# Relative-bias products in the dense format, three of them at the first boundary, and the new norm's reciprocal ahead at every boundary

**Trace summary.** The page is one execution under the profiler, slowest core; times in us unless marked ns, Lnnn a source line. Parts: engine busy times, 40 slices in busy tenths (PEclk is TensorE's granted clock), DMA queues, the critical chain, the costliest instruction groups (busy, mean ns, idle before and its releaser), DMA issues.

```text
span 1654.1 us, 35020 instructions
## 1 busy us (share of the span) xinstructions
PE 1591.9 (96%) x14201; PEld 1494.9 (90%) x14201; DVE 1104.8 (67%) x2260; ACT 941.5 (57%) x1980; POOL 346.6 (21%) x409
## 2 busy tenths in 40 slices
PE   7998999998999999999999999999999999999998
PEld 6977987898889999897999999888999988899998
DVE  4775686566488865665689974766766566676664
ACT  6752664455256654445566764547676554567754
POOL 4231222233123322000313420201201210031010
PEclk9987896899799999899889999999999999999999
DMA  6320221134255555252336665544444655454452
GB/s 204 116 79 3 87 82 52 34 110 148 82 168 187 172 176 166 72 183 90 115 126 206 190 218 185 174 142 158 145 145 150 198 172 178 152 158 140 149 168 89
DMA packets 64977, 230.41 MB, mean 139 GB/s; under 512 B 7313, under 2 KB 9489, under 8 KB 64817
## 3 DMA queue, kind: packets, MB, share of 16 engines
q1 hardware_dynamic: 59792, 217.67, 41.2%
q0 software_dynamic: 4160, 8.98, 1.9%
q10 hardware_dynamic: 864, 1.52, 0.2%
HBM read 222.91 MB, written 5.24 MB: 138 GB/s over the span
## 4 chain that ended last, share of the span: by engine, by line
PE 76%; DVE 13%; ACT 5%; issue 4%; POOL 1%; DMA 1%; ACTq 0%; SPq 0%; DVEq 0%; POOLq 0%
PE ps L615 74%; DVE splitL L2259 4%; DVE arena L2267 3%; PE ps L619 2%; ACT splitH L1668 2%; ACT arena L1673 1%; DVE mixT L2264 1%; DVE arena L2264 1%; ACT sq L1673 1%; ACT L1673 1%; DVE arena L2275 1%; DMA ring<-wst 1%; POOL sq L3082 1%; ACT arenaR L1673 0%; DVE mixT L2267 0%
## 5 line engine op out<-in xcount | busy, mean ns | idle before, releaser
L2259 DVE TENSOR_TENSOR splitL<-ring,splitH 128x512 fp32r<-128x512 f32 x767 | 562.8, 763 | 245.9 <-ACT splitH L1668 237.2
L615 PE MATMUL ps<-aH,splitH 128*128 128x256 f32 (+2 forms) x2232 | 663.7, 298 | 14.5 <-DVE arena L2275 5.8
L615 PE MATMUL ps<-aH,splitL 128*128 128x256 f32 (+2 forms) x2232 | 643.0, 289 | 0.0
L615 PE MATMUL ps<-aL,splitH 128*128 128x256 f32 (+2 forms) x2232 | 628.0, 287 | 0.0
L1668 ACT ACTIVATE splitH<-ring 128x512 fp32r<-128x512 f32 x824 | 479.4, 623 | 134.4 <-PE ps L615 122.9
L615 PEld LDWEIGHTS ps<-aH,splitH 128*128 128x128 f32 x2232 | 432.3, 194 | 33.4 <-issue 15.8
L615 PEld LDWEIGHTS ps<-aH,splitL 128*128 128x128 f32 x2232 | 432.7, 194 | 0.0
L615 PEld LDWEIGHTS ps<-aL,splitH 128*128 128x128 f32 x2232 | 422.6, 192 | 0.4
L615 PE MATMUL ps<-arenaR,splitH 128*128 128x256 f32 (+2 forms) x1856 | 350.6, 289 | 8.6 <-DVE arenaR L2264 6.2
L615 PEld LDWEIGHTS ps<-arenaR,splitH 128*128 128x128 f32 x1856 | 292.9, 192 | 10.3 <-issue 6.4
L615 PE MATMUL ps<-arenaR,splitL 128*128 128x256 f32 (+2 forms) x928 | 265.3, 286 | 0.0
(11 more groups left out here) (207 smaller groups left out, 1272.0 us busy)
## 6 DMA issues: line engine op xcount, KB each, us to landing
ring<-wst SPq DMA_DIRECT2D x412, 512.0 KB, 3.8
mem_scratch<-arenaR POOLq DMA_DIRECT2D x16, 128.0 KB, 4.1
arenaR<-mem_scratch POOLq DMA_DIRECT2D x4, 512.0 KB, 8.6
rel_scratch<-arena POOLq DMA_DIRECT2D x8, 255.5 KB, 4.4
arena<-x SPq DMA_DIRECT2D x2, 512.0 KB, 4.9
arena<-mem POOLq DMA_DIRECT2D x2, 512.0 KB, 4.2
arena<-rel_scratch POOLq DMA_DIRECT2D x1, 1024.0 KB, 9.0
out<-arena ACTq DMA_DIRECT2D x4, 256.0 KB, 2.0
```

Source lines behind the costliest of these rows:

```text
L615: return pe.matmul(out, lhsT, rhs, start=start, stop=stop)
L2259: dve.tensor_tensor(lo, raw, hi.bitcast(F32), ALU.subtract).then_inc(*inc(("lo_dve", q)))
```

**Timings so far.**

| what | us |
|---|---|
| median of 3 runs (lowest to highest) | 1655.83 (1654.34 to 1656.16) |
| the profiled execution's own time | 1656.0 |
| its span in the profile | 1654.1 |
| TensorE busy in the span | 1591.9 (96%) |
| VectorE busy | 1104.8 (67%) |
| ScalarE busy | 941.5 (57%) |
| GpSimd busy | 346.6 (21%) |

**Task.**

```python
hs = hs + keep * rms_norm(mix, norm_w[i, 1])
f = conv_ffn(rms_norm(hs, norm_w[i, 2]), ffn_w_up[i], ffn_conv_w[i], ffn_conv_b[i], ffn_w_down[i])
hs = hs + keep * rms_norm(f, norm_w[i, 3])
...
bias = rel_bias[rel_bucket(idx - qpos[None, :, None])]     # rel_bias is 32 x 8
logits = logits + jnp.moveaxis(bias, -1, 2).astype(jnp.float32)
```

**Modification.** The bias tables are loaded right after the first layer's sums. GpSimd pads the one-hot table to 512 columns and rounds it to fp32r; the 32 x 8 bias table is rounded to fp32r and the rest kept beside it. A head's product is now two fp32r matmuls of 512 columns. Three heads are made at the end of the first boundary, behind the spreading of r2; five stay in f0, wherever a bank is idle. ScalarE copies each product out in VectorE's place, the first three ahead of the rounding of the normed tiles. At all boundaries VectorE takes the new norm's reciprocal before the first scale and add.

```diff
--- before.py
+++ after.py
@@ -26,6 +26,7 @@
 NUNIT = 412
 AHEAD = 4
 QGDN = 104
+RELS = 3
 PARTS = ((1, 2), (0,))
 EPS = 1e-6
 LATE = T - N - 2
@@ -69,7 +70,7 @@
     ("ml_act", "lia lfa lfe lfl mtok me pa pab pq hn ogs hH"),
     ("ml_dve", "tgb lfn bb cc0 cc MM mrow fm2 WD vt hh p1 p2 p3 p5 pf hnd hT hL"),
     ("aside_pe", "rel mtr"),
-    ("aside_act", "msq mss mH"),
+    ("aside_act", "msq mss mH rrep"),
     ("att_pe", "iwp ix lg pt pv ytr"),
     ("att_act", "iwT rl ex pTa mex mpTa"),
     ("matt_pe", "mlg mpt mpv mytr"),
@@ -474,7 +475,8 @@
         ftop = top[0]
         rrep = al(8, 511)
         relb = al(8)
-        hot = al(511)
+        hot = al(512)
+        hotR, relH, relL = al(512, r=True), al(8, r=True), al(8, r=True)
         top[0] = ftop
         mtop = top[0]
         memx = al(2, D)
@@ -773,6 +775,14 @@
                     t = mm(psum[b][:, o:o + W_], tok(x)[0:W_, q:q + 1].broadcast_to([W_, 128]), ident[0:W_, 0:W_])
                 return t
 
+            def biases(h):
+
+                b = bg.get("rel", h)
+                w.wait_ge("rcut")
+                mm(psum[b][:, :], relH[0:32, h:h + 1].broadcast_to([32, 128]), hotR[0:32, :], True, False)
+                mm(psum[b][:, :], relL[0:32, h:h + 1].broadcast_to([32, 128]), hotR[0:32, :], False, True).then_inc(*inc(("rel", h)))
+                bg.put(b, ("rrep", h))
+
             def add_norm(mix, i, n):
                 w.wait_ge("nsq", mix, 7)
                 tally(psum[0][:, 0:4], sq[:, 7], n)
@@ -792,6 +802,9 @@
                 w.wait_ge("tr2", i)
                 tokens_out(b, "r2", n).then_inc(*inc(("nRb", i)))
                 bg.put(b, ("nm", i, 3))
+                if mix == "gdn":
+                    for h in range(RELS):
+                        biases(h)
 
             def lead(outs, rhs, n, need):
 
@@ -1212,14 +1225,10 @@
                     name, ("ffn_w_down", layer), NF, both(fH[:, :, drop:n], fL[:, :, drop:n], n - drop), n - drop, need2)
 
             def rel():
-                yield 8.0
-                for h in range(8):
-                    b = bg.get("rel", h)
-                    w.wait_ge("rb")
-                    t = mm(psum[b][:, 0:511], relb[0:32, h:h + 1].broadcast_to([32, 128]), hot[0:32, :])
-                    t.then_inc(*inc(("rel", h)))
-                    yield 4.0
-                    bg.put(b, ("rrep", h))
+                for h in range(RELS, 8):
+                    yield from room(bg, 1)
+                    biases(h)
+                    yield 0.6
                 done.add(("rel",))
 
             def mlv():
@@ -1634,8 +1643,8 @@
                     w.wait_ge("oL" if k < 12 else "oLp", k // 4)
 
                 yield from mix_sums("gdn", ("gdn_w_out", 0), 16, both(oH, oL), T, oneed)
+                add_norm("gdn", "f0n", T)
                 spawn(("rel",))
-                add_norm("gdn", "f0n", T)
                 yield from ffn("f0", 0, "f0n", T, 0)
                 yield from until("rel")
                 add_norm("f0", "mln", T)
@@ -1701,11 +1710,18 @@
                 scale(i, 0, hs, g, n)
                 scale(i, 1, hs, g, n)
 
+            def biases(h):
+                w.wait_ge("rel", h)
+                a(rrep[:, h, :], ps("rel", h)[:, 0:511], ACT.Copy).then_inc(*inc(("rrep", h)))
+
             def add_norm(mix, i, n):
                 w.wait_ge("nS1", mix)
                 a(tok("s1", n), psum[0][:, 0:GROUPS[n]], ACT.Sqrt, bias=V("eps", 0), scale=1.0 / D).then_inc(*inc(("ts1", mix)))
                 w.wait_ge("tu", mix)
                 a(tok("s2", n), tok(ENERGY[mix][1], n), ACT.Sqrt, bias=V("eps", 0), scale=1.0 / D).then_inc(*inc(("ts2", i)))
+                if mix == "gdn":
+                    for h in range(RELS):
+                        biases(h)
                 highs(i, n)
 
             def lead(tiles):
@@ -2243,7 +2259,8 @@
                 last()
 
             def rel():
-                for _ in range(9):
+                for h in range(RELS, 8):
+                    biases(h)
                     yield
 
             run({"main": main, "gates": gates, "core": core, "vtr": vtr, "inv": inv, "tri": tri, "out": out, "rel": rel, "mlv": mlv, "mls": mls,
@@ -2354,10 +2371,10 @@
                     w.wait_ge("nhi", i, j)
                     tt(pair(aL, j, n), pair(mixT, j, n), pair(aH, j, n).bitcast(F32), ALU.subtract).then_inc(*inc(("nlo", i, j)))
 
+                w.wait_ge("ts2", i)
+                dve.reciprocal(tok("r2", n), tok("s2", n)).then_inc(*inc(("tr2", i)))
                 scale(0)
                 add(0)
-                w.wait_ge("ts2", i)
-                dve.reciprocal(tok("r2", n), tok("s2", n)).then_inc(*inc(("tr2", i)))
                 scale(1)
                 normed(0)
                 add(1)
@@ -2687,13 +2704,8 @@
                 yield from (mix_sums(name, NF, n, hsT) if name == "f0" else mix_out(NF))
 
             def rel():
-                yield
-                yield
-                for h in range(8):
-                    w.wait_ge("rel", h)
-                    cp(rrep[:, h, :], ps("rel", h)[:, 0:511]).then_inc(*inc(("rrep", h)))
-                    if h < 7:
-                        yield
+                for h in range(RELS, 8):
+                    yield
 
             def mlv():
                 w.wait_ge("vt1")
@@ -3235,15 +3247,23 @@
                 yield from (mix_sums if name == "f0" else mix_out)(name, NF, n - drop)
 
             def rel():
-                pool.dma_start(relb[0:32, :], arr["rel_bias_2"]).then_inc(*inc(("rb", 0), by=16))
-                pool.dma_start(hot[0:32, :], arr["hot"]).then_inc(*inc(("rb",), by=16))
-                yield
-                yield
                 for h in range(8):
-                    if h < 7:
-                        yield
                     w.wait_ge("rrep", h)
                     pool.dma_start(scr[h], rrep[:, h, :]).then_inc(*inc(("r1", h), by=16))
+                    if h >= RELS:
+                        yield
+
+            def tables():
+
+                pool.dma_start(relb[0:32, :], arr["rel_bias_2"]).then_inc(*inc(("rb", 0), by=16))
+                pool.dma_start(hot[0:32, 0:511], arr["hot"]).then_inc(*inc(("rb",), by=16))
+                pool.memset(hot[0:32, 511:512], 0.0).then_inc(*inc(("rpad",)))
+                w.wait_ge("rb")
+                w.wait_ge("rpad")
+                pool.tensor_copy(hotR[0:32, :], hot[0:32, :])
+                pool.tensor_copy(relH[0:32, :], relb[0:32, :]).then_inc(*inc(("rhi",)))
+                w.wait_ge("rhi")
+                tt(relL[0:32, :], relb[0:32, :], relH[0:32, :].bitcast(F32), ALU.subtract).then_inc(*inc(("rcut",)))
 
             def mem():
                 w.wait_ge("nRb", "f1n")
@@ -3375,6 +3395,7 @@
                 feed.ahead(3)
                 yield from gdn()
                 yield from mix_sums("gdn", 16, T)
+                tables()
                 yield from ffn("f0", T, 0)
                 yield from mlstm()
                 yield from ffn("f1", N + 2, 2)
```

**Predicted.** TensorE was taken to bound the feed-forward layer after the first boundary. The terms 6.9 + 3.3 - 0.7 + 0.9 = 10.4 us saved gave a forecast of 1645.5 us, range 1641.5 to 1649.5.

**Outcome.** Faster: a run takes 0.67% less time than it did.

The changed kernel takes 1644.18 us (median of 5 runs, 1637.61 to 1647.64) beside 1654.34 us for the kernel before (1652.32 to 1656.16): a ratio of 0.9933, 95% interval 0.9904 to 0.9962. Its profiled execution is the longest of the five, 1647.64 us, with a span of 1645.8 us, 8.3 us under the span before.

What follows compares the result with a forecast made beforehand.

Steps and rivals of the forecast that it cites:

- the one put first: Feed-forward layer after the first boundary: TensorE bounds it, so each microsecond of its own work removed counts; 6.9 us.
- The product's price: Feed-forward layer after the first boundary: a product falls from about 1.15 to 0.47 us, five stay; 6.9 us removed.
- The reciprocal at the second and third boundary: Reciprocal about 2 us sooner, second broadcast follows at once, normed tiles some 1.6 us sooner; 3.3 us for both boundaries.
- The first boundary: Early reciprocal's gain is spent there: three products at clock 0.50 and ScalarE's copies delay the rounding; 0.7 us lost.
- The clock: Around the first boundary: busier TensorE may get full clock before 454, worth up to 1.8 us; half counted, 0.9 us.
- The slower side: Layer's first 30 us: late start and copies keep half clock, costing 15 us, about 1660 us; chance of slower 0.03.

**Why the prediction was right, and where its sum was not.**

The forecast was 1645.5 us in a range of 1641.5 to 1649.5, clearly faster; 1644.18 us was measured. The main cause is the one put first: the eight bias products cost TensorE less of the feed-forward layer behind the first boundary, which it bounds. At equal clock (a stretch's length less what it lost to a granted clock below 1.00) that layer fell from 215.8 us to 209.8. About 2.0 us of the 6.0 are the five products that stay and are cheaper, about 3.7 the three that left the layer; those three cost the first boundary some 2.3 us, so that moving them gave next to nothing beyond their new format. The second cause is nearly as large, the early reciprocal: alone in the kernel before, it brought 1652.18 us down to 1648.02 (ratio 0.9972, interval 0.9956 to 0.9987), and left the layer at 215.8. Boundaries below are measured from the first norm's reciprocal to the next layer's first matmul.

- **The product's price.** 0.47 us was forecast for two dense matmuls of 512 columns, and 6.9 us saved. A product measured 0.66 us from its start to the next dense matmul, which again took 0.1 us longer: 0.76 us. The old format, with 1.15 us, had its successor's delay counted and the new one had not. This term was mis-sized, and a second delay was left out on both sides: the matmul ahead of a product holds TensorE 0.09 us longer too, which makes 0.85 and 1.24 us. Eight times 1.24 less five times 0.85 is 5.7 us, 1.2 less than forecast; the layer shows 6.0. With the old f32 product put back in the changed kernel, the layer was 1.8 us longer and the first boundary 2.56 us longer.
- **The reciprocal at the second and third boundary.** 3.3 us was forecast for the two. They became 8.01 us instead of 8.25 and 7.65 instead of 9.05, together 1.6. The third gave 1.40, most of the 1.6 that its wait had cost. At the second, the kernel before had spread the first factor at full clock in 1.25 us and waited 1.75; the changed one runs both spreads in 4.30 us, and its granted clock in that boundary is 0.51 where it was 0.68. The step that failed took the wait off and left every other duration as it was, as if the clock stayed the same. At equal clock the second boundary did shrink, from 8.25 x 0.68 = 5.6 us to 8.01 x 0.51 = 4.1. That the early reciprocal brought the lower clock there is not shown.
- **The first boundary.** A loss of 0.7 us was forecast, because three copies on ScalarE stand ahead of the rounding: 0.56 was measured. With all eight products left in the layer the boundary took 6.94 us instead of 10.30, and with only the copies put behind the rounding 7.83 (about 1.1 us of either difference because full clock lasted longer into that boundary). So the products and copies eat what the reciprocal gives there; the pause was no free place. It was no worse place than the layer either: the kernel with all eight there took 1647.23 us.
- **The clock.** 0.9 us was counted for a full clock that comes back sooner. It came back about 3.5 us after the layer's first matmul, before about 4.0, which is worth 0.3 us, and a stretch of half clock near the layer's end took more than that back. Across the variants it came 3.5 to 11.2 us after that matmul, and cost the layer's start 1.7 to 5.6 us.
- **The slower side.** Half clock for the first 30 us of the layer did not occur; the longest, 11.2 us, held a wait of 3.9 us for a bank (a slice of the memory that matmuls write) that late copies gave back.

That the median fell by 10.2 us, so near to the sum of 10.4, is in part luck: the terms that the profiles show are 6.0 + 0.24 + 1.40 - 0.56 = 7.1 us, with the layer at equal clock. That lies in the measured interval (0.9962 of 1654.34 us is 6.3 us less). In the profiled pair 1.4 us went back to the clock in the layer, and 2.6 us came from stretches that the change does not touch. A second set of runs gave 1640.29 us beside 1652.18, a ratio of 0.9941 (0.9918 to 0.9964); there the span times the mean granted clock fell by 7.1 us, and the rest of the 11.9 us goes with a higher mean clock, 0.9505 beside 0.9484.

The Trainium skill, TensorE: Matmul & The Clock Gate, section Terms, prices throttled time as its length times the missing share of the clock. The traces agree: taken so, the first feed-forward layer is 215.8 us long in both kernels with eight old products in it, and 209.8 us in both profiles of the changed one, while its plain length differs by up to 0.7 us between kernels with the same products.

Open stays why undoing the reciprocal in the changed kernel brought it to 1651.74 us, 7.6 us above the changed kernel's first 1644.18 and 11 above its second 1640.29, which was measured on another chip. Its trace shows 3.4 us at the boundaries and 2.6 more lost to the clock in the layer; the rest goes with a mean granted clock of 0.9457 against 0.9505 that no experiment explained. Open too is whether products in the pause bring the full clock back sooner. The copies' move from VectorE to ScalarE was not tried alone; TensorE was busy for all of the layer's long stretches before and after it, so it had little to gain there.

**What to carry to other kernels.**

Take a matmul's price with its neighbours: a short one of another shape among dense ones costs its own time and the delay of both neighbours, in the new form as in the old. Work put into a pause of one engine is only free if what it hands to the others, here three copies ahead of the rounding, does not stand before the work that ends the pause; moving such copies back may turn into a wait for the memory that they release. Where a saving is half a per cent, compare lengths of the same stretch at equal clock, since the times alone did not separate these variants.

**What was not expected of the hardware.**

Ahead of the first boundary all eight profiles run the same matmuls, but reach the first norm's reciprocal after 432.1 to 440.8 us, with half-clock stretches of other lengths: 8.7 us of scatter, though no edit touches these matmuls. Times of one kernel follow: the changed kernel's five runs go from 1637.61 us at a mean granted clock of 0.952 to 1647.64 at 0.946, and a difference of 0.006 of 1645.8 us is 9.9 us, nearly all of the 10.0 between them.

Half clock also came in the midst of dense work. In the changed kernel's layer TensorE was busy for all of this window of the trace, at 0.50, with a DMA share of 0.00:

```profile
652.90:656.90 4.00, 4.00 (x22) 3.99 (x22) 1.29 (x2) 1.15 (x2) 0.00 (x0) 0.50 0.00 0
```
